# Cross attentions: the last pair's query results added inside the softmax stage, and the first transposes waiting for ScalarE's copy alone

## The diff under test

ScalarE's copy and VectorE's two last additions of the last pair leave the query stage and become two small functions. The attention calls them: the copy on ScalarE after the exponentials of units 0 and 1, the additions on VectorE after the maxima of units 2 and 3, one each. TensorE's first transpose waits for the copy alone; the wait for the two additions moves to just before the first product with the values. The buffers of the attention move from 0 KB to 92 KB (124 KB in the last one), since the products that still run read a buffer at 0 KB. The same instructions are done as before.

```diff
@@ cross_inputs, ScalarE
                     self.copy_first(act, i, p1[:, :], bank(i))
-                    act.wait_ge(*s['w_p'].at(7 * i + (5 if i else 2)))
-                    act.activation(q[:, 2 * i, lo], ps[:, bank(i), lo], ACT.Copy).then_inc(*s['w_c11'].up())
+                    if i < n_pairs - 1:
+                        act.wait_ge(*s['w_p'].at(7 * i + (5 if i else 2)))
+                    if i < n_pairs - 1:
+                        act.activation(q[:, 2 * i, lo], ps[:, bank(i), lo], ACT.Copy).then_inc(*s['w_c11'].up())
@@ cross_inputs, VectorE
                     self.combine_first(dve, i, p1[:, :], u[:, :], v3[:, :], q[:, 2 * i + 1, hi], bank(i))
-                    self.combine_last(dve, i, u[:, :], q[:, 2 * i + 1, lo], q[:, 2 * i, hi], bank(i))
+                    if i < n_pairs - 1:
+                        self.combine_last(dve, i, u[:, :], q[:, 2 * i + 1, lo], q[:, 2 * i, hi], bank(i))
@@ cross_inputs, end
         self.q_done = [s['w_c11'].at(n_pairs), s['w_c'].at(2 * n_pairs)]
+        made, b = [s['w_p'].at(7 * n_pairs - 2 + j) for j in range(3)], bank(n_pairs - 1)
+        v_done = s['w_u'].at(3 * n_pairs)
+
+        def late_act(act):
+            act.wait_ge(*made[0])
+            act.activation(q[:, nh - 2, lo], ps[:, b, lo], ACT.Copy).then_inc(*s['w_c11'].up())
+
+        def late_dve(dve, part):
+            if part == 0:
+                dve.wait_ge(*v_done)
+            dve.wait_ge(*made[part + 1])
+            dst = (q[:, nh - 1, lo], q[:, nh - 2, hi])[part]
+            dve.tensor_tensor(dst, u[:, :], ps[:, b + 2 + part, 0:256], ALU.add).then_inc(*s['w_c'].up())
+        return late_act, late_dve
@@ attention, TensorE
                     if i == 2 and evac is None:
-                        for done in self.q_done:
-                            pe.wait_ge(*done)
+                        pe.wait_ge(*self.q_done[0])
 ...
                     p, part = divmod(i - 6, 4)
+                    if late and p == 0 and part == 0:
+                        pe.wait_ge(*self.q_done[1])
@@ attention, ScalarE
+                    if late and i == 2:
+                        late[0](act)
@@ attention, VectorE
+                    if late and i in (2, 3):
+                        late[1](dve, i - 2)
                     if 0 <= i - 1 < n:
                         scale_rows(i - 1)
@@ cross
-        self.cross_inputs(out, mem, mem_d, g_mem, g_x, k, v, q, groups)
-        self.attention(groups, 0, 4, None, self.residual_fill(self.tiles(o)))
+        late = self.cross_inputs(out, mem, mem_d, g_mem, g_x, k, v, q, groups)
+        self.attention(groups, 92 if nh == 4 else 124, 4, None, self.residual_fill(self.tiles(o)), late=late)
```

More of the change, by code:

```diff
@@ L1305, in open_scores, with attention @@
             mm.then_inc(*self.s['scored'].up())
-    def attention(self, groups, kb, opened, evac, fill=None, weights=None):
+    def attention(self, groups, kb, opened, evac, fill=None, weights=None, late=None):
         s, ps = self.s, self.ps
```

## The program it belongs to

```python
def memory_cross_attention(h, m, w_q, w_kv, w_o):      # layers 1 and 2; layer 3 has heads of 256
    q = (h @ w_q).reshape(B, S, X_HEADS, X_HEAD_DIM)
    k, v = jnp.split(m @ w_kv, 2, axis=-1)
    ...
    s = jnp.einsum('bqhd,bkhd->bhqk', q, k) * X_HEAD_DIM ** -0.5
    p = jax.nn.softmax(s, axis=-1)
    o = jnp.einsum('bhqk,bkhd->bqhd', p, v).reshape(B, S, X_HEADS * X_HEAD_DIM)
    return o @ w_o
```

## The kernel as it stood

| What | Value |
|---|---|
| Median of 3 runs | 2944.58 us (2944.35 to 2946.43) |
| Profiled execution, its own time | 2944.98 us |
| Its span in the profile | 2943.7 us |
| TensorE matmuls (PE) busy | 2873.0 us, 98% |
| VectorE (DVE) busy | 1631.0 us, 55% |
| ScalarE (ACT) busy | 657.2 us, 22% |
| Share of the chain that ended last | PE 92%, DVE 7%, issue 1% |
| Mean granted TensorE clock | 0.995 |

### One profiled run, no edit

The page is one execution under the profiler, slowest core; times in us unless marked ns, Lnnn a source line. Parts: engine busy times, 40 slices in busy tenths (PEclk is TensorE's granted clock), DMA queues, the critical chain, the costliest instruction groups (busy, mean ns, idle before and its releaser), DMA issues.

```text
span 2943.7 us, 36398 instructions
## 1 busy us (share of the span) xinstructions
PE 2873.0 (98%) x14792; PEld 1974.0 (67%) x14792; DVE 1631.0 (55%) x3300; ACT 657.2 (22%) x1367; POOL 0.3 (0%) x5
## 2 busy tenths in 40 slices
PE   8999999999999999999999999999999999999998
PEld 3557488888544574888885445455554865688886
DVE  5685644453336855566746983445442633666654
ACT  5651310000136513100000021422220102222200
POOL 0000000000000000000000000000000000000000
PEclk9999999999999999999999999999999999999999
DMA  4013122222211131222221111211112331222222
GB/s 145 29 50 101 51 93 86 86 93 101 79 60 50 68 110 65 91 75 86 86 100 65 52 56 58 72 45 45 45 44 80 120 108 43 72 86 87 91 95 79
DMA packets 61942, 224.26 MB, mean 76 GB/s; under 512 B 6992, under 2 KB 7248, under 8 KB 61264
## 3 DMA queue, kind: packets, MB, share of 16 engines
q1 hardware_dynamic: 61776, 221.94, 22.4%
HBM read 219.82 MB, written 2.10 MB: 75 GB/s over the span
## 4 chain that ended last, share of the span: by engine, by line
PE 92%; DVE 7%; issue 1%; DMA 0%; ACT 0%; SPq 0%; DVEq 0%; ACTq 0%
PE ps L1596 28%; PE ps L647 17%; PE ps L1058 15%; PE ps L1046 8%; PE ps L1111 4%; PE ps L1384 2%; PE ps L1357 2%; PE ps L1073 2%; PE ps L1369 2%; PE ps L2278 1%; PE ps L2753 1%; PE ps L2062 1%; PE ps L2083 1%; DVE probs L1487 1%; DVE shaped L1463 1%
## 5 line engine op out<-in xcount | busy, mean ns | idle before, releaser
L1058 PE MATMUL ps<-h,ring 128*128 128x512 f32 x784 | 361.9, 605 | 0.0
L1596 PE MATMUL ps<-h,ring 128*128 128x256 f32 x1136 | 271.0, 382 | 8.5 <-DVE u L1618 4.6
L1058 PEld LDWEIGHTS ps<-h,ring 128*128 128x128 f32 x784 | 142.7, 190 | 158.7 <-issue 152.6
L1596 PEld LDWEIGHTS ps<-h,ring 128*128 128x128 f32 x1136 | 215.9, 191 | 44.0 <-issue 8.7
L1596 PE MATMUL ps<-h_sums,w_sums 128*128 128x256 f32 x1008 | 224.4, 379 | 0.0
L1596 PEld LDWEIGHTS ps<-h_sums,w_sums 128*128 128x128 f32 x1008 | 191.5, 190 | 26.0
L647 PE MATMUL ps<-hid_sums,d_sums 128*128 128x256 f32 x720 | 171.2, 379 | 1.0 <-DVE hid_sums L1555 1.0
L647 PEld LDWEIGHTS ps<-hid_sums,d_sums 128*128 128x128 f32 x720 | 136.6, 190 | 20.2 <-issue 1.8
L1537 DVE TENSOR_TENSOR d_sums<-ring 128x512 f32<-128x512 f32 (+1 forms) x48 | 31.5, 655 | 171.8 <-DMA ring<-stream_dram 146.7
L1369 PEld LDWEIGHTS ps<-constants,probs 128*128 128x128 f32 x560 | 62.7, 141 | 79.2 <-DVE probs L1487 60.0
L1111 PE MATMUL ps<-o_x,ring 128*128 128x512 f32 x256 | 112.2, 593 | 0.0
(11 more groups left out here) (608 smaller groups left out, 4782.2 us busy)
## 6 DMA issues: line engine op xcount, KB each, us to landing
ring<-stream_dram SPq DMA_DIRECT2D x395, 512.0 KB, 3.6
bias<-bias_dram SPq DMA_DIRECT2D x8, 448.0 KB, 4.5
mem<-mem_dram SPq DMA_DIRECT2D x3, 1024.0 KB, 4.8
x<-x_dram SPq DMA_DIRECT2D x4, 512.0 KB, 8.1
out_dram<-x SPq DMA_DIRECT2D x8, 256.0 KB, 2.2
rope_ab<-ropes_dram SPq DMA_DIRECT2D x4, 256.0 KB, 8.3
s_big<-s_big_dram SPq DMA_DIRECT2D x1, 1024.0 KB, 7.0
constants<-constants_dram SPq DMA_DIRECT2D x1, 768.0 KB, 11.3
```

The source lines that it names most:

```text
L1058: mm = pe.matmul(out, w, r, start=(k == 0), stop=(k == len(rhs) - 1))
L1596: mm = pe.matmul(ps[:, bank + at, 0:256], w(k), x(k), start=start and k == 0, stop=k == 3, skip_group_check=not start)
```

## Expected

TensorE was taken to bound the kernel: three times 2.31 us is 6.93 us, with 0.48 us in the last attention 7.4 us, less 0.1 us is 7.3 us, from 2944.58 to 2937.3 us, range 2935.4 to 2939.0.

## Measured

| What | Before | After |
|---|---|---|
| Median | 2944.14 us (2943.23 to 2946.43, 6 runs) | 2934.11 us (2931.95 to 2934.93, 6 runs) |
| Span of the profiled execution | 2943.7 us | 2932.5 us |
| PE busy | 2873.0 us | 2869.0 us |

The account below looks back on a forecast made before the run.

Parts of the forecast that it names:

- the place and the wait that goes: Cross attentions: the first transpose follows the last query product at once, TensorE's wait goes and its work stays; 2.31 us each.
- the size of the gap: TensorE's idle time between last query product and first transpose in each cross attention: 2.31 us, three times 6.93 us.
- set the middle attention equal to the first: Middle cross attention: has the program of the first, so the same 2.31 us was taken for it.
- the second transposes of the last attention: Last cross attention: a further wait before the second transpose goes too, giving back 0.48 us.
- The 0.1 us taken off for remaining waits: Around the first transposes: waits that remain, taken off the 7.4 us gain to give 7.3 us.
- The other side: VectorE paces the attentions: additions return, 0.84 us each, 2.5 us in all; 0.48 us lost; near 2940.2 us; within 0.2%, chance 0.16.

## Review

### Why the prediction missed: right place, one term left out

**The main cause.** In each of the three cross attentions TensorE stood idle between the last query product and the first transpose, because VectorE's two last additions had to come before the first maximum and the softmax could only start behind them. The change took that idle time away, and with it a stretch at about half the clock that followed it in two attentions. From the start of the last query product to the residual the three attentions took 22.21, 23.08 and 30.13 us before and 19.69, 19.70 and 25.97 us after. The differences make 10.06 us, and the measured gain is 10.03 us (2944.14 to 2934.11 us, ratio 0.9964 with 0.9952 to 0.9976). With idle time of 2.38 us put back into the changed kernel, and its softmax work still done ahead, the kernel took 2944.67 us, as slow as before.

**Right: the place and the wait that goes.** The prediction said that the first transpose would follow the last product at once, since the maxima, exponentials and scalings of two units fit beside the last three products. It does: it starts 1.72 us behind the start of the last product instead of 4.20 us, and that is the length of the product's eight instructions at 0.216 us each.

**Too small: the size of the gap.** The prediction took 2.31 us from the idle time in the row, which counts from the modelled end of the last matmul. The row of the last product is 1.89 us long, but where nothing holds TensorE up, the next matmul starts 1.72 us after its start. From start to start the gap cost 4.20 - 1.72 = 2.48 us. That is 7.44 us for the three, against 6.93 us.

**The step that failed: the clock was left out.** The prediction priced the gap by its idle time alone and had no term for what the matmuls behind it take. It set the middle attention equal to the first without reading it; the idle time is the same 2.31 us there, but not what follows. Behind the gap the granted clock was 0.53 in the middle attention and 0.64 over the slow stretch of the last: TensorE ran at 1.2 GHz for much of it instead of 2.4 GHz, and one matmul of the scores took 1.06 us instead of 0.60 us. With the gap of the kernel before filled by five matmuls that nobody needs, the first transpose came as late as ever, the clock stayed at 1.00, and the intervals were 22.22, 22.22 and 28.52 us. So the clock was worth 0.86 and 1.61 us, 2.47 us in all, which is most of the 2.7 us between the forecast gain of 7.3 us and the measured one of 10.0 us. The Trainium skill, in "TensorE: Matmul & The Clock Gate", Part 1 (the HAM clock gate), says of the clock that "the default state is throttled, and activity releases the throttle", with two levels. The traces agree in kind: the granted clock in the three attentions was 0.53 or 0.64 behind idle time and 1.00 wherever the gap was filled or removed. It was also 1.00 behind the bare gap of the first attention.

**Too large: the second transposes of the last attention.** The prediction counted a gain of 0.48 us for the wait of the second unit's transposes there. With the clock kept up and the gap left, the last attention still took 2.55 us more than in the changed kernel, of which the first transpose explains 2.48 us; 0.07 us remain. In the changed kernel TensorE does the second unit's transposes right behind the first ones, but then it waits 0.43 us before the third unit's, until VectorE has scaled their rows. That scaling comes behind ScalarE's copy of the first transpose and the exponentials after it; the prediction saw this chain in the first two attentions and not in the last. The 0.1 us taken off for remaining waits was not found either.

**The sum that holds:** 3 x 2.48 = 7.44 us of gap, 2.47 us of clock, and 0.15 us of small shifts make 10.06 us.

**The other side did not happen.** The additions among the softmaxes, feared at 2.5 us, cost nothing that shows: in the first attention the interval shrank by 2.52 us where the first transpose came 2.48 us earlier. The second addition runs beside the transposes.

**The two parts of the change.** With the additions and the copy moved, but the first transposes waiting for the additions too, the kernel took 2935.62 us, and each attention 0.74 to 0.76 us more than in the changed kernel. The relaxed wait is thus worth 2.26 us of the 10.06 us, and the moved additions and copy the other 7.8 us; these two were not tried apart. With the softmax buffers moved alone the kernel took 2943.41 us beside 2943.69 us: their place is worth nothing.

**Left open.** Why the clock fell behind the gap of the middle and last attentions and not behind the equal one of the first was not settled. It was so in all three profiled executions with a bare gap: the kernel before, the same with its softmax buffers moved, and the changed kernel with the idle time put back. The transfers of the weights alone are not the reason that the matmuls were slow: with the gap filled the middle attention ran at full clock beside 371 GB/s, and in the last the slow stretch had only 79 GB/s.

### What to carry to other kernels

A gap on the engine that sets the time costs its own length, from start to start, and perhaps a slow stretch behind it. Read the granted clock and the mean durations of the matmuls that follow each gap before giving it a price, and read every repetition of a stage, since two equal programs may differ in this. Where one engine's last results are not needed until later, put its next stage's first work ahead of them and let the consumer wait only for what it reads.

### What the runs showed of the hardware that I had not expected

- After 2.31 us without matmuls the granted clock was 0.53 over the next 3.6 us in one attention and 0.64 over 4.7 us in another, and 1.00 in a third; with the idle time at 2.38 us in the changed kernel it was 0.52, 0.61 and 1.00 in the same places. In the run where the first transposes waited for the two moved additions too, the idle time was 0.56 us and the clock stayed at 1.00.
- Five matmuls without use, ten instructions of 0.216 us in the idle time, kept the clock at 1.00 and shortened the middle and the last attention by 2.47 us together, though TensorE had more work. The times of whole executions (ratio 0.9995, 0.9986 to 1.0004) could not show it.
- A float32 matmul of 128x256 stands in the trace as two instructions 0.216 us apart; ten matmuls took 4.3 us.
